# Attention of a two-layer mixer trunk: from 128x256 score tiles to 128x512, with one combine per block of 512 queries

## The diff under test

Items become one key tile against 512 queries. Each of the two maps fills a bank of its own (two pairs of banks, in turn), Exp reads both banks at once, and on the diagonal the mask is a 128-row matmul per map with zeros in all rows but one. Weighted sums of one block of 512 queries lie in banks 4 to 6 (one set), three sums of 130 columns to a bank. VectorE copies each bank to SBUF when its last sum is complete, and then combines, squares and reduces the four query tiles there in five wide operations. The root comes from GpSimd, as a power of -0.5, per block. Blocks go in rising order; QK projections of later heads, and half of head 0's, are put one to every five items, and the transposes of a block eight items after its end; those of the last block come behind the first unit of the pooling stage.

The diff, with removed stretches that the listing above shows cut short, and without allocations and the host's mask arrays:

```diff
@@ -17,7 +17,6 @@
 NS = 3
 SLOT = 4608
 NPP = 33
-QORDER = (7, 0, 6, 1, 5, 2, 4, 3)
 NP = 16 + 1040
 
 
@@ -37,15 +36,28 @@
 BLOCK_NO = {b: i for i, b in enumerate(BLOCKS)}
 
 
-ITEMS = [(pos, qb, kt) for pos, qb in enumerate(QORDER) for kt in range(2 * qb + 2)]
+ITEMS = [(h, qb, kt, kt - 4 * qb) for h in range(4) for qb in range(4) for kt in range(4 * qb + 4)]
 POOL_UNITS = [(g, hp) for g in (3, 2, 1, 0) for hp in range(2)]
 
 
-def qk_after(i):
-
-    if i == 6:
-        return 2
-    return 1 if i > 6 and (i - 6) % 9 == 0 else 0
+FIRST_QK = [(0, 0), (0, 4), (0, 1), (0, 5)]
+LATER_QK = [(h, u) for h in range(4) for u in (0, 4, 1, 5, 2, 6, 3, 7) if (h, u) not in FIRST_QK]
+BLOCK_END = [g for g, (h, qb, kt, r) in enumerate(ITEMS) if r == 3]
+BACKGROUND = [[] for _ in ITEMS]
+for _n, _hu in enumerate(LATER_QK):
+    BACKGROUND[5 * _n].append(("QK",) + _hu)
+for _n, _g in enumerate(BLOCK_END[:-1]):
+    BACKGROUND[_g + 8].append(("TE", _n // 4, _n % 4))
+def o_place(j, m):
+    a = 2 * j + m
+    return 4 + a // 3, (a % 3) * 130
 
 
 class Banks:
@@ -249,81 +268,85 @@
 
         holder = {}
 
+        def qk_matmul(h, u, k, b):
+            if h not in holder:
+                holder[h] = k8(weights(l, f"QK{h}"), 256)
+            key = ("QK", l, h, u)
+            if k == 0:
+                open_bank(key, b)
+            col0, tb = (u // 4) * 128, u % 4
+            ins = pe.matmul(out=PS[:, b, :], lhsT=holder[h][:, k, col0:col0 + 128],
+                            rhs=HT[:, k, tb * 512:(tb + 1) * 512], start=(k == 0), stop=(k == 7))
+            if k == 7:
+                filled(ins, key)
+            if u == 7 and k == 7:
+                last_use[(l, f"QK{h}")] = key
         def qk_unit(h, u, b):
-            if u == 0:
-                holder["W"] = k8(weights(l, f"QK{h}"), 256)
...
-            qk_unit(0, u, 4 + u % 4)
+            for k in range(8):
+                qk_matmul(h, u, k, b)
+        def te_unit(h, qb):
+            n = 4 * h + qb
+            key = ("TE", l, h, qb)
+            pe.wait_ge(S.onb, 16 * l + n + 1)
+            open_bank(key, 7)
+            for j in range(4):
+                ins = pe.transpose(out=PS[:, 7, :].bitcast(BF16)[:, j * 128:(j + 1) * 128], in_=M.ONB[:, n % 2, j, :],
+                                   identity=M.IDENT[:])
+            filled(ins, key)
+        def scores(g):
+            h, qb, kt, r = ITEMS[g]
+            c0 = 128 * max(r, 0)
+            b0 = 2 * (g % 2)
+            wait_drained(("QK", l, h, 4 + kt // 4))
+            wait_drained(("QK", l, h, qb))
+            if g < 2:
+                pe.wait_ge(S.drained[b0], B.n[b0])
+            open_bank(("S", l, g), b0 + 1)
+            for m in range(2):
+                ins = pe.matmul(out=PS[:, b0 + m, c0:512], lhsT=M.QK[:, h % 2, 2, kt * 128:(kt + 1) * 128],
+                                rhs=M.QK[:, h % 2, m, qb * 512 + c0:(qb + 1) * 512],
+                                start=True, stop=(r < 0), skip_group_check=True)
+                if r >= 0:
+                    ins = pe.matmul(out=PS[:, b0 + m, c0:c0 + 64], lhsT=M.MA[:], rhs=M.MB[:],
+                                    start=False, stop=True, skip_group_check=True)
+            filled(ins, ("S", l, g))
+        def weighted(g):
+            h, qb, kt, r = ITEMS[g]
+            wait_drained(("S", l, g))
+            for j in range(max(r, 0), 4):
+                for m in range(2):
+                    b, c = o_place(j, m)
+                    first = kt == 0 and c == 0
+                    if first:
+                        open_bank(("O", l, h, qb, b), b)
+                    ins = pe.matmul(out=PS[:, b, c:c + 130], lhsT=M.PTB[:, g % 3, m, j * 128:(j + 1) * 128],
+                                    rhs=M.VA[:, kt, h, 0:130], start=first, stop=(r == j), skip_group_check=True)
+                    if (r, j, m) in ((1, 1, 0), (2, 2, 1), (3, 3, 1)):
+                        filled(ins, ("O", l, h, qb, b))
+        for n, (h, u) in enumerate(FIRST_QK):
+            qk_unit(h, u, 4 + n)
         for t in range(12, 16):
             wait_drained(("V", l, t))
         pe.wait_ge(S.zero, 3 * (l + 1))
-
-        def te_unit(h, half):
...
-        te_unit(3, 1)
+        scores(0)
+        scores(1)
+        for g in range(len(ITEMS)):
+            if g + 2 < len(ITEMS):
+                scores(g + 2)
+            weighted(g)
+            for kind, h, n in BACKGROUND[g]:
+                if kind == "QK":
+                    qk_unit(h, n, 7)
+                else:
+                    te_unit(h, n)
 
 
         Wp = k8(weights(l, "PIN"), 512)
@@ -348,6 +371,8 @@
             for j in range(2):
                 proj_fm(Wg, g * 128, 2 * hp + j, ("GB", l, ui, j), rr % 8)
                 rr += 1
+            if ui == 0:
+                te_unit(3, 3)
             if ui > 0:
                 pool_mm(ui - 1, rr)
                 rr += 2
@@ -485,20 +510,12 @@
             for tb in range(4):
                 b = wait_full(("GA", l, c, tb))
                 drain(act.activation(out=M.YA[:, c, tb * 512:(tb + 1) * 512], in_=PS[:, b, :], func=AF.Silu), b)
-        for h in range(4):
-            for i, (pos, qb, kt) in enumerate(ITEMS):
...
-                       bias=EPS).then_inc(S.osq, 1)
+        for g, (h, qb, kt, r) in enumerate(ITEMS):
+            c0 = 128 * max(r, 0)
+            b = wait_full(("S", l, g))
+            drain(act.activation(out=M.PTB[:, g % 3, :, c0:512], in_=PS[:, b - 1:b + 1, c0:512], func=AF.Exp,
+                                 scale=0.125), b)
 
         act.wait_ge(S.const, 2 * l + 2)
 
@@ -673,84 +690,72 @@
             b = wait_full(("QK", l, h, u))
             cs = slice((u % 4) * 512, (u % 4 + 1) * 512)
             if u >= 4:
-                ins = dve.tensor_copy(out=M.QK[:, h % 2, 2, cs], in_=PS[:, b, :])
+                drain(dve.tensor_copy(out=M.QK[:, h % 2, 2, cs], in_=PS[:, b, :]), b)
             else:
                 dve.tensor_copy(out=M.QK[0:64, h % 2, 0, cs], in_=PS[0:64, b, :])
-                ins = dve.tensor_copy(out=M.QK[64:128, h % 2, 1, cs], in_=PS[64:128, b, :])
-            drain(ins, b)
...
-            step(dve.reciprocal(out=ST2[:, 32:48], in_=ST2[:, 16:32]))
+                drain(dve.tensor_copy(out=M.QK[64:128, h % 2, 1, cs], in_=PS[64:128, b, :]), b)
+        def te_out(h, qb):
+            b = wait_full(("TE", l, h, qb))
+            ya = M.YA[:, h, qb * 512:(qb + 1) * 512]
+            drain(dve.scalar_tensor_tensor(out=ya, in0=PS[:, b, :].bitcast(BF16)[:, 0:512], scalar=ST[:, 9:10], in1=ya,
+                                           op0=ALU.mult, op1=ALU.mult), b)
+        def o_out(h, qb, b, n):
+            wait_full(("O", l, h, qb, b))
+            a = 3 * (b - 4)
+            drain(dve.tensor_copy(out=M.OS.rearrange("p j m c -> p (j m c)")[:, a * 130:(a + n) * 130],
+                                  in_=PS[:, b, 0:n * 130]), b)
+        def combine(h, qb):
+            for b in range(4, 7):
+                wait_drained(("O", l, h, qb, b))
+            step(dve.reciprocal(out=M.RS[:], in_=M.OS[:, :, :, 128]))
             stepped()
-            dve.tensor_tensor(out=M.ONB[:], in0=M.OUN[:], in1=ST2[:, 32:48].unsqueeze(2).to_broadcast([128, NT, 128]),
-                              op=ALU.mult).then_inc(S.onb, 1)
...
-            qk_out(0, u)
+            step(dve.tensor_scalar(out=M.RS[:, :, 1], in0=M.RS[:, :, 1], scalar1=ST[:, 8:9], scalar2=None, op0=ALU.mult))
+            step(dve.tensor_tensor(out=M.OUN[:], in0=M.OS[:, :, 0, 0:128],
+                                   in1=M.RS[:, :, 0].unsqueeze(2).to_broadcast([128, 4, 128]), op=ALU.mult))
+            stepped()
+            step(dve.tensor_tensor(out=M.T1[:], in0=M.OS[:, :, 1, 0:128],
+                                   in1=M.RS[:, :, 1].unsqueeze(2).to_broadcast([128, 4, 128]), op=ALU.mult))
+            stepped()
+            step(dve.tensor_tensor(out=M.OUN[:], in0=M.OUN[:], in1=M.T1[:], op=ALU.add))
+            stepped()
+            step(dve.tensor_tensor(out=M.T1[:], in0=M.OUN[:], in1=M.OUN[:], op=ALU.mult))
+            stepped()
+            dve.tensor_reduce(out=M.OSS[:], in_=M.T1[:], op=ALU.add, axis=mybir.AxisListType.X).then_inc(S.oss, 1)
+        def onb(h, qb):
+            n = 4 * h + qb
+            dve.wait_ge(S.orstd, 16 * l + n + 1)
+            if n >= 2:
+                wait_full(("TE", l, (n - 2) // 4, (n - 2) % 4))
+            dve.tensor_tensor(out=M.ONB[:, n % 2, :, :], in0=M.OUN[:],
+                              in1=M.OR[:, 1, :].unsqueeze(2).to_broadcast([128, 4, 128]), op=ALU.mult).then_inc(S.onb, 1)
+        for h, u in FIRST_QK:
+            qk_out(h, u)
         for tb in range(4):
             wait_drained(("GA", l, 3, tb))
         dve.wait_ge(S.lam, 4 * l + 4)
-        for h in range(4):
-            te_left = [0, 1] if h > 0 else []
...
-        te_out(3, 1)
+        due = None
+        for g, (h, qb, kt, r) in enumerate(ITEMS):
+            if r in (1, 2, 3):
```

(140 more changed lines are left out.)

## The computation

```python
def diff_attention(q, k, v, lam):          # q, k: (B, H, 2, S, 64); v: (B, H, S, 128)
    mask = key_chunk[None, :] <= q_chunk[:, None]              # chunks of 64
    s = jnp.einsum('bhmqd,bhmkd->bhmqk', qb, k) * 64 ** -0.5
    p = jax.nn.softmax(jnp.where(mask, s, -jnp.inf), axis=-1)
    a = p[:, :, 0] - lam * p[:, :, 1]
    return jnp.einsum('bhqk,bhkd->bhqd', a, v)
# per layer:
#   z = rms_norm(x, pre_g) @ w_in     -> q, k, v, gates and the inputs of two other mixers
#   y_a = rms_norm(diff_attention(q, k, v, lam), subln_g) * (1 - lam_init)
#   y_b = pooling mixer, y_c = spatial gating mixer
#   branch_n = (y_n * silu(gate_n)) @ w_branch_n
#   x = x + rms_norm(sum_n sigmoid(h @ w_merge_n) * branch_n @ w_out, post_g)
```

## Where the time went without the edit

| | |
|---|---|
| time, median of 3 | 1688.94 us (1688.62 to 1707.38) |
| profiled execution | 1686.86 us; span of its slowest core 1685.8 us |
| PE busy | 1482.0 us, 88% of the span |
| PE weight loads | 770.9 us, 46% |
| DVE busy | 760.0 us, 45% |
| ACT busy | 755.2 us, 45% |
| POOL busy | 338.5 us, 20% |
| mean granted TensorE clock | 0.956 of full speed |
| chain that ended last | PE 74%, issue 9%, DVE 9%, DMA 3%, ACT 3% |

### One profiled run, no edit

The page is one execution under the profiler, slowest core; times in us unless marked ns, Lnnn a source line. Parts: engine busy times, 40 slices in busy tenths (PEclk is TensorE's granted clock), DMA queues, the critical chain, the costliest instruction groups (busy, mean ns, idle before and its releaser), DMA issues.

```text
span 1685.8 us, 27782 instructions; the slowest of 8 cores (1674.5 to 1685.8 us)
## 1 busy us (share of the span) xinstructions
PE 1482.0 (88%) x8976; PEld 770.9 (46%) x9120; DVE 760.0 (45%) x1490; ACT 755.2 (45%) x1350; POOL 338.5 (20%) x297
## 2 busy tenths in 40 slices
PE   2899899879897999999838998998798979999997
PEld 1445566644343444444324465566343434444443
DVE  4414555466364224422644145554653642253225
ACT  6226676845453223222362366768454522232223
POOL 1000000004033333333300000000140423333343
PEclk9899999989998999999958999999899989999999
DMA  8321220201411444543230201110022123445442
GB/s 244 56 26 14 26 27 2 26 1 15 82 29 29 85 69 67 85 85 64 40 60 14 28 11 27 26 18 11 1 37 61 29 38 76 81 111 128 85 78 101
DMA packets 43354, 88.14 MB, mean 52 GB/s; under 512 B 2256, under 2 KB 33744, under 8 KB 39120
## 3 DMA queue, kind: packets, MB, share of 16 engines
q0 software_dynamic: 36592, 65.57, 24.5%
q1 hardware_dynamic: 6336, 20.12, 3.4%
q10 hardware_dynamic: 288, 0.66, 0.1%
HBM read 143.53 MB, written 8.39 MB: 90 GB/s over the span
## 4 chain that ended last, share of the span: by engine, by line
PE 74%; issue 9%; DVE 9%; DMA 3%; ACT 3%; DVEq 1%; SPq 0%; POOL 0%; ACTq 0%; POOLq 0%
PE PS L203 20%; PE PS L409 19%; PE PS L419 9%; PE PS L310 9%; PE PS L210 7%; PE PS L282 6%; DVE OT L863 2%; DMA RING<-w_c 1%; DMA X<-x 1%; PE PS L286 1%; DVE XS L661 1%; PE PS L233 1%; PE PS L433 1%; DVE VN L808 1%; DVE OUN L724 1%
## 5 line engine op out<-in xcount | busy, mean ns | idle before, releaser
L203 PE MATMUL PS<-HT,RING 128*128 128x512 bf16 x1718 | 395.8, 383 | 27.1 <-DVE YA L692 13.2
L409 PE MATMUL PS<-HT,RING 128*128 128x512 bf16 x1508 | 347.6, 385 | 11.1 <-DMA RING<-w_c 4.8
L494 ACT ACTIVATE PTB<-PS 128x512 bf16<-128x512 f32 x576 | 291.8, 581 | 125.9 <-PE PS L282 107.7
L845 DVE TENSOR_TENSOR M<-PS,GT 128x512 f32<-128x512 f32 x192 | 132.5, 691 | 374.4 <-PE PS L419 277.3
L583 ACT ACTIVATE GT<-PS,VPP 128x512 bf16<-128x512 f32 x192 | 131.5, 687 | 352.7 <-PE PS L409 352.6
L203 PEld LDWEIGHTS PS<-HT,RING 128*128 128x128 bf16 x1792 | 173.5, 99 | 224.3 <-issue 34.0
L409 PEld LDWEIGHTS PS<-HT,RING 128*128 128x128 bf16 x1536 | 151.9, 99 | 196.9 <-issue 21.2
L310 PE MATMUL PS<-VA,PTB 128*128 128x130 bf16 x2176 | 220.3, 222 | 21.1 <-ACT PTB L494 11.7
L282 PE MATMUL PS<-QK 128*128 128x256 bf16 (+1 forms) x1152 | 210.9, 269 | 0.0
L310 PEld LDWEIGHTS PS<-VA,PTB 128*128 128x128 bf16 x2176 | 142.9, 98 | 80.4 <-issue 38.8
L951 POOL TENSOR_TENSOR M<-M 128x512 f32<-128x512 f32 x64 | 80.5, 1258 | 286.6 <-DVE M L845 286.6
(11 more groups left out here) (107 smaller groups left out, 1421.1 us busy)
## 6 DMA issues: line engine op xcount, KB each, us to landing
RING<-w_c POOLq DMA_DIRECT2D x32, 1152.0 KB, 9.3
RING<-w_in_p POOLq DMA_DIRECT2D x14, 1024.0 KB, 11.3
X<-x SPq DMA_DIRECT2D x16, 512.0 KB, 14.6
RING<-w_out_p POOLq DMA_DIRECT2D x8, 1024.0 KB, 8.8
y<-X SPq DMA_DIRECT2D x16, 512.0 KB, 2.8
RING<-w_in_p POOLq DMA_DIRECT2D x8, 512.0 KB, 8.1
GREP<-post_g_rep SPq DMA_DIRECT2D x2, 512.0 KB, 4.2
GREP<-pre_g_rep ACTq DMA_DIRECT2D x1, 512.0 KB, 5.9
```

The costliest lines, as they stand in the source:

```text
L203: ins = pe.matmul(out=PS[:, b, :], lhsT=W[:, k, col0:col0 + 128], rhs=HT[:, k, tb * 512:(tb + 1) * 512], start=(k == 0), stop=(k == 7))
L409: ins = pe.matmul(out=PS[:, b, :], lhsT=W[:, (n * 8 + k) * 128:(n * 8 + k + 1) * 128], rhs=HT[:, k, tb * 512:(tb + 1) * 512], start=(k == ...
L494: drain(act.activation(out=M.PTB[:, i % 4, :, c0:256], in_=Sb[:, :, c0:256], func=AF.Exp, scale=0.125), b)
L845: drain(dve.tensor_tensor(out=(M.M0, M.M1, M.M1)[n][:], in0=PS[:, b, :], in1=M.GT[:, n, :], op=ALU.mult), b)
```

## Expected

TensorE was taken to bound attention: 186 us per layer, plus 10 us behind Exp and three waits of about 2 us, about 203; 42 less per layer, 84 in all: 1605 us. With room for unseen waits 1612, range 1588 to 1650.

## Timing with the edit

The kernel now needs 2.7% less time.

The kernel took 1647.61 us (median of 4 runs, 1646.72 to 1648.92) against 1688.78 us for the kernel before; the ratio is 0.973, 95% interval 0.966 to 0.980. That is 41 us less, where the prediction named 1612 us, 77 us less, in a range of 1588 to 1650. The measured time lies 2.4 us inside the upper end of that range, at about half of the forecast gain.

What follows compares the result with a forecast made beforehand.

Steps and rivals of the forecast that it cites:

- The columns stay the same, and Exp stays below TensorE's need: Attention, per layer: TensorE keeps its columns and needs 186 us with masks and transposes; ScalarE's Exp needs about 134 us.
- Masks and transposes cost 0.08 us each: TensorE in attention: 128 masks and 64 transposes per layer, about 0.08 us each by estimate, hand-over included.
- The end wait of 8.2 us and the table loads vanish: The 8.2 us wait for the last head's norm goes, and the root's table loads, 1.28 us each and as much to return.
- Diagonal tiles cost 0.6 us per block, 10 us: At each of 16 blocks short diagonal tiles leave TensorE behind Exp, about 0.6 us by estimate, 10 us in all.
- VectorE holds TensorE three times per layer, 2 us each, 6 us: Where a head begins, its four-item block ends while VectorE still combines the block before: about 2 us, three times.
- The way to the other side, VectorE at 4 us per block, about 1735 us: TensorE may wait for most of VectorE's 4.5 us per block: 32 x 4 us on top of 1605; slower given 0.02.
- The doubt held against it: Against VectorE holding TensorE at every block: copies come before the combine, and most blocks last 7 us or more.

## Looking back

### Why the gain was there, and why it was half of the forecast

The kernel gained 41 us because TensorE lost less time in attention beyond what its columns need at full clock: per layer 66.7 us before and 46.2 us after, from the first score matmul to the first projection behind the attention, with the same columns but for four QK units that had come ahead of that stretch. Of these 20.5 us, 9.9 are the mask: a one-row matmul between 128-row ones cost about 0.2 us beyond its columns (64 masks, 12.9 us), a zero padded one next to nothing (128 masks, 3.0 us). Another 8.2 us are the wait at the end for the last head's norm. Scores and weighted sums together lose 6.7 us less, from two changes against each other: weighted sums lose 15.4 us less, scores 8.7 us more. Against that, the other transposes lose 4.8 us more, since they share one PSUM bank, bank 7, with the QK projections.

Two of these were taken back by themselves. With one-row masks in the new kernel the time was back at 1686.5 to 1690.4 us, the whole gain; with padded masks alone the old kernel gained 10 us. The padding is thus what lets the wide tiles pay: they need twice as many masks. With the last transposes put back at the end of the attention the new kernel took 1660.1 to 1661.8 us, so deferring them is worth 13 us. What the wide tiles, the order of the blocks and the places of the QK units each did to scores and weighted sums no run took apart.

The other half of the forecast gain was held back by VectorE, which copies bank 7 and the banks of the sums (4 to 6) out and combines the sums of a block in between: with most of the combine left out and the uses of bank 7 moved apart the new kernel took 1594.5 us, 53 us less.

The Trainium skill, "TensorE: Matmul & The Clock Gate", section "Why this matters for your kernels", has it that a single matmul of 32 rows takes the time of one with 128. Between 128-row matmuls that is not what these traces show: a one-row mask there costs 0.15 to 0.2 us more than a 128-row one. The Trainium skill, "TensorE: Matmul & The Clock Gate", section "Part 2: What happens when you issue a matmul", says that weights are loaded ahead of running matmuls when the row groups don't conflict or the load goes to the background buffer: the traces show a load ahead for the 128-row mask (its load starts 0.05 us before its matmul, with the scores ahead of it), and none for the one-row mask nor for the load behind it (0.00 to 0.01 us).

The sum of the forecast came to 1605 us, and 1612 was said with room for waits not seen; the time was 43 us over the sum. That it still fell into the range, by 2.4 us, is luck: for VectorE's hold on TensorE the sum has 6 us per layer, and taking most of that hold away gave 26 us per layer. Step by step:

- *The columns stay the same, and Exp stays below TensorE's need.* Right. Four Exp of 1024 columns took 3.85 us, 0.96 each (0.97 forecast).
- *Masks and transposes cost 0.08 us each.* Too dear for the new masks (0.03 us of columns and 0.02 us lost). The sum started from columns and so took every old loss as gone; that the padded mask would bring half of what TensorE won was in it without being named.
- *The end wait of 8.2 us and the table loads vanish.* Right for the wait, in the main: put back, it was 8.03 us, and with about 1.5 us for a lower clock behind it. But 3.05 us came back at the new place of the transposes (0.92 us for the norm, 2.13 us of the next projection for bank 7), so that deferring them is worth 13 us in two layers. The table loads did go, from eight in the first attention to one; what they cost was not tried alone.
- *Diagonal tiles cost 0.6 us per block, 10 us.* About right: scores lose 11.9 us, of which 2.2 us is the wait for the first Exp, behind a table load of 1.28 us. The single waits for Exp are mostly 0.49 us.
- *VectorE holds TensorE three times per layer, 2 us each, 6 us.* The waits that were meant, for the sum banks, came to 4.7 us. But as the price of VectorE's combine this is the term that failed. With 2.9 us of the 4.3 us combine left out the kernel took 1615.3 us, 32 us less: 16 us per layer, 1 us per block. VectorE took its work in the order of the program, so a copy of a bank that came due during a combine waited for its end (the copy of bank 7 for the combine from 141.5 to 145.8 us, and TensorE 1.49 us for that copy): not only the sum banks where a head begins, but bank 7 as well.
- *Nothing was put down for bank 7.* QK units and transposes share it, and TensorE stood 13.5 us per layer for it: 6.8 us before QK, mostly behind a combine, and 6.7 us before transposes, which came one item behind a QK unit and waited 0.8 to 1.1 us each for its casts. With the two moved apart the kernel took 1633.5 us, 14 less; with that and the short combine 1594.5 us. The stretch was then 191 us. The forecast had 196 for it (203 less the four QK units ahead), and 190 without its 6 us for VectorE: with VectorE's hold mostly out of the way, the rest of the sum comes out.
- *The way to the other side, VectorE at 4 us per block, about 1735 us (1733 by its own figures).* The mechanism was the right one, at a quarter of its price. The doubt held against it, that the copies come before the combine, is true of a block's own sum banks and not of bank 7.

The combine and the shared bank, 53 us together, are large enough for the 43 us that the sum was too low, though not all of the combine can be left out in a kernel that computes the reference. How much of the old masks' loss was on the path differs: padding took 9.6 us of it away per layer in the old kernel and made attention about 6 us shorter; cutting the padding added 25.5 us in the new one and made it 19 us longer.

### What to carry to other kernels

When an engine looks full, subtract columns from the distance between starts: the loss shows where records overlap too much to show idle time. Before work is put "between" other work, follow the one bank and the one in-order engine that it needs to be free again, and ask what long operation stands ahead of the copy. Try to keep matmuls in one chain at the same number of rows; here a padded operand was cheaper than a short one.

### What the runs showed of the hardware

A one-row matmul in a chain of 128-row ones cost 0.1 us on entering and 0.1 us on leaving, at full clock (6.3 and 6.6 us for 64 masks of a layer in the kernel before, 13.4 and 15.1 us for 128 in the new one). GpSimd took 1.01 us for a power of 128x4 elements, and VectorE waited up to 1.7 us for it. In the new kernel the granted clock fell to the lower of its two levels, 1.2 GHz, for part of a stretch early in the attention (start and end of the stretch, length, busy time of each engine, clock, DMA):

```profile
core 1: us, PE busy (x) PEld busy (x) DVE busy (x) ACT busy (x) POOL busy (x), PEclk, DMA share, GB/s
121.00:124.00 3.00, 0.84 (x12) 0.52 (x10) 0.39 (x1) 2.82 (x3) 0.00 (x0) 1.00 0.00 0
124.00:128.00 4.00, 4.00 (x24) 1.88 (x21) 0.00 (x0) 0.76 (x2) 0.00 (x0) 0.57 0.00 0
128.00:140.00 12.00, 11.50 (x111) 7.27 (x108) 9.22 (x17) 7.96 (x11) 1.23 (x2) 1.00 0.00 1
```

TensorE stood 2.16 us for the first Exp, and the QK unit that began 0.8 us later took 3.33 us from its start to the next matmul, where most others took 1.72 or 1.73; no run took this apart. The same level came behind the wait of 8.03 us for the last norm, where 64 projections took about 1.5 us more.
